# Key norms from the diagonal of the key-by-key products, in a hybrid decoder layer on 8 cores

## The chip, the cores and the metric

One Trainium2 chip; the kernel runs on its 8 cores at once, on two dies of four. The metric is the device time in microseconds (us) of the slowest core. Every core runs the same program on another eighth of the prompt's output and on one sample sequence. The engines of a core are TensorE (PE), VectorE (DVE), ScalarE (ACT), GpSimd (POOL) and SyncE (SP), which issues the DMAs.

## What is computed

One inference step of one layer: window attention, a gated delta rule and cross-attention to a memory on one input projection, then a gated merge and a SwiGLU block. The part that matters here is the delta rule's keys, cut from the reference:

```python
def _l2norm(x):
    return x * lax.rsqrt(jnp.sum(x * x, axis=-1, keepdims=True) + EPS)
...
k = _l2norm(k.reshape(Bsz, L, B_HEADS, B_DK))          # 4 heads of 128
...
decay = jnp.exp(jnp.where(tri, gcum[..., :, None] - gcum[..., None, :], -jnp.inf))
kb = kc * bc[..., None]
a = jnp.where(strict, jnp.einsum('nbhid,nbhjd->nbhij', kb, kc) * decay, 0.0)
rhs = jnp.concatenate([vc * bc[..., None], kb * jnp.exp(gcum)[..., None]], axis=-1)
sol = lax.linalg.triangular_solve(a + eye, rhs, ...)
...
S = S * exp(g_last) + einsum('bhck,bhcv->bhkv', k_i * exp(g_last - g_i), v_new)
```

All inputs and outputs are fp32.

## The kernel before

Every core recomputes the recurrent state over the 1024 tokens that end with its own 128, so the keys and values of eight chunks of 128 tokens (t = 0 to 7) are needed on each core. The order of the work is written out by hand in `schedule()`: one list of steps, which each engine walks in the same order, doing its share of each step. The engines are tied together by semaphores alone, and a wait blocks everything behind it on its engine. In PSUM, `claim(bank, name, count)` makes PE wait until the last holder of the bank was read.

The first 150 us run over four pairs of chunks (j = 0 to 3) and, within each, over eight projections `("kv", j, f)`: four key heads (f = 0 to 3), then four value heads. A `kv` unit is 24 matmuls of 128x260 (three products of high and low parts); DVE turns it into a convolution of four taps (lines 1370 and 1372) in `ykv`. `("conv", j, 0)` is ScalarE's Silu that writes the two key chunks `kt[:, 2j]` and `kt[:, 2j+1]`; `("conv", j, 1)` does the same for the values.

`("kn", t)` is the key norm. ScalarE squares the chunk into `sqk`; PE multiplies `sqk` with a matrix of ones (line 579, 128x512), so that every partition holds the sum; ScalarE takes Ln and Exp of it (`root`, line 1057), which gives 1/norm over the whole tile in `rkb`; DVE multiplies the chunk by it (line 1378).

`("par", ...)` and `("sums",)` form the decays from 36 columns a partition: `gc` (the running sum), `beta`, `eg`, `kdx`, `cb` (line 1407) and `bke`. `xs` splits the normalised x into a high part on ScalarE (`x_hi`, line 1031) and a low part on POOL (`x_lo`, line 361), which PE's `kv` units of the next pair need.

`("prep", t)` and `("pa", t)` build chunk t of the matrix `a`. POOL writes diagonal matrices of `cb` (`diagonal(t)`, line 1734, one chunk ahead); PE transposes the values (line 594), spreads the diagonals over all partitions (lines 598 and 599, bank 5) and forms the key-by-key products (line 602, bank 4, traced as line 497); ScalarE computes Relu of `gc` minus that row, then Exp of the negative (lines 1091 and 1093); DVE multiplies products and decay into `at` (line 1420); POOL cuts out the small diagonal blocks (line 1770).

After the eighth `prep`, at about 171 us, DVE runs `rope` (lines 1451 to 1459), normalises the memory rows (line 1345) and inverts the small blocks (lines 1432 and 1433), while PE goes through the remaining projections with weights that come through a ring of six DMA buffers (`landed`). The DMAs of the ring wait for counts of `gemm` and `panel`. From there to the end (chunk recurrence, merge, SwiGLU) the change touches two small products in `rope`, the scales of two exponents in `kq`, and the numbers of some waits.

Of the kernel before, what the change touches and what calls it, by code (L numbers as in the profile page):

```python
# [6 lines left out]
F32 = mybir.dt.float32  # L7
# [9 lines left out]
P = 128  # L17
# [21 lines left out]
K_SEL = K_EPS + 2  # L39
K_FIRST = K_SEL + 8  # L40
K_MEAN, K_LE, K_GT, K_M32 = (K_FIRST + P * i for i in range(4))
K_COLS = K_FIRST + 4 * P

# [12 lines left out]
def constants():  # L56
# [12 lines left out]
    c[:, K_EPS], c[:, K_EPS + 1] = EPS, P * EPS  # L69
    half = 32  # L70
# [17 lines left out]
def schedule():  # L88
# [73 lines left out]
def build(nc, io):  # L162
# [29 lines left out]
    def flat(ap):  # L192
# [65 lines left out]
    ealog = sb("ealog", [P, BH])  # L258
    rd_lo, = before(("rd_lo", BH * P, F32R))
# [12 lines left out]
    cb_hi, cb_lo = part(cb_hi_, 0, 9, BH), cc[:, :, 0:BH]  # L272
    hp = lambda j: part(hpre, SLOT * j, KT, W0)
# [41 lines left out]
        silu sqk_ok kn_mm rk_ok kn_ok par_z par_e par_l par_g par_m par_x par_ok rd_ok kk_mm vt_mm rb_mm e_rd  # L315
# [155 lines left out]
    def _(pe):  # L471
# [55 lines left out]
        for step in steps:  # L527
# [1429 lines left out]
```

## Time and profile before

| | us |
|---|---|
| median of the three runs (524.96, 526.31, 596.91) | 526.31 |
| the profiled execution | 524.68 |
| its span, first to last instruction of the slowest core | 522.9 |

The profile is of one execution, told for the slowest core.

| engine | busy us | share of the span | instructions |
|---|---|---|---|
| PE | 487.2 | 93% | 4107 |
| DVE | 237.7 | 45% | 531 |
| ACT | 176.3 | 34% | 346 |
| POOL | 109.7 | 21% | 124 |

How to read it: the program has stages with different limits, so the shares say little on a single edit. What a stage waits for is read from the list of waits, and what sets its end from the chain of waits, which is followed back from the last instruction to what released each piece. The granted clock is the share of TensorE's full 2.4 GHz that the chip allowed; it has two levels, 1.00 and half of that (1.2 GHz), and a value between them is a mean over the stretch. Matmuls overlap, so the time that a group of them adds to PE is read from one start to the next.

### The profile page before, as it was taken

Reading aid. Unit: us, or ns where it says so; the run is one execution under the profiler, and the core shown is the slowest. Engines: PE = TensorE matmul, PEld = TensorE weight load, DVE = VectorE, ACT = ScalarE, POOL = GpSimd, SP = SyncE. Lnnn points to the kernel's source line nnn. Section 1 sums busy time; section 2 is a strip of 40 time slices with the busy share of each in tenths; the row PEclk is TensorE's granted clock in tenths of the full one; section 3 lists DMA queues with packets and bytes.
Section 4 is the critical chain, followed back from the end, with each engine's and each line's share of the span. In section 5 each row is a group of like instructions: output and inputs, shape, how many; then the busy total and the mean of one; then the engine's idle time right before and its main releaser. Section 6 shows DMA issues by size and latency. Waiting matters only on the chain.

```text
span 522.9 us, 9910 instructions; the slowest of 8 cores (519.2 to 522.9 us)
## 1 busy us (share of the span) xinstructions
PE 487.2 (93%) x4107; PEld 448.4 (86%) x4107; DVE 237.7 (45%) x531; ACT 176.3 (34%) x346; POOL 109.7 (21%) x124
## 2 busy tenths in 40 slices
PE   2689999999999999899899999999998999999995
PEld 1488988989999997548779899998998999999994
DVE  0477797666751896685313456532206111111002
ACT  2655846365566223523825112112012100000101
POOL 0193440335542690022000000001520000000001
PEclk9798999899999999799989999999998999999999
DMA  8972630002436684145628222136995999999991
GB/s 229 336 209 79 167 103 1 1 1 82 162 111 213 194 276 136 39 150 175 183 81 266 97 83 81 41 123 198 307 332 179 299 290 298 292 284 277 293 294 44
DMA packets 29788, 91.61 MB, mean 175 GB/s; under 512 B 3464, under 2 KB 8604, under 8 KB 29232
## 3 DMA queue, kind: packets, MB, share of 16 engines
q1 hardware_dynamic: 29600, 90.92, 55.9%
q8 instruction: 33, 0.54, 0.5%
q10 hardware_dynamic: 144, 0.05, 0.1%
q14 instruction: 11, 0.09, 0.1%
HBM read 88.61 MB, written 2.42 MB: 174 GB/s over the span
## 4 chain that ended last, share of the span: by engine, by line
PE 78%; DVE 9%; ACT 8%; issue 2%; DMA 2%; POOL 1%; SPq 0%; DVEq 0%; ACTq 0%
PE psum L492 40%; PE psum L573 14%; PE psum L497 6%; PE psum L627 3%; DVE tmp L1432 2%; ACT z L967 2%; DVE tmp L1433 2%; ACT big L967 2%; DMA kc<-in_k_const 2%; ACT L965 1%; ACT bT L967 1%; POOL x_lo L361 1%; PE psum L539 1%; PE psum L939 1%; PE psum L579 1%
## 5 line engine op out<-in xcount | busy, mean ns | idle before, releaser
L492 PE MATMUL psum<-hlast,ring 128*128 128x132 f32 (+2 forms) x672 | 86.0, 285 | 0.0
L492 PEld LDWEIGHTS psum<-hlast,ring 128*128 128x128 f32 x672 | 81.0, 191 | 2.8 <-issue 1.3
L492 PE MATMUL psum<-vb,ring 128*128 128x132 f32 x672 | 75.9, 276 | 0.0
L492 PEld LDWEIGHTS psum<-vb,ring 128*128 128x128 f32 x672 | 75.8, 190 | 0.0
L1372 DVE SCALAR_TENSOR_TENSOR z<-psum,vec,z 128x256 f32<-128x256 f32 x96 | 46.5, 484 | 3.4
L965 ACT ACT_TABLE_LOAD x26 | 33.4, 1283 | 41.3 <-DVE z L1372 16.0
L573 PE MATMUL psum<-x_lo,w_hi 128*128 128x260 f32 (+1 forms) x280 | 40.9, 291 | 0.6 <-POOL x_lo L361 0.6
L492 PE MATMUL psum<-at,ring 128*128 128x132 f32 x352 | 39.8, 276 | 0.0
L492 PEld LDWEIGHTS psum<-at,ring 128*128 128x128 f32 x352 | 39.7, 190 | 0.0
L573 PEld LDWEIGHTS psum<-x_lo,w_hi 128*128 128x128 f32 x280 | 37.2, 195 | 1.3 <-POOL x_lo L361 0.8
L1708 DVE TENSOR_TENSOR big<-psum,rb 128x264 f32<-128x264 f32 x22 | 9.4, 432 | 59.2 <-PE psum L492 56.9
L573 PE MATMUL psum<-x_hi,w_hi 128*128 128x260 f32 x168 | 27.8, 309 | 5.2 <-ACT x_hi L967 5.2
L573 PEld LDWEIGHTS psum<-x_hi,w_hi 128*128 128x128 f32 x168 | 23.2, 199 | 9.2 <-ACT x_hi L967 6.0
L1822 POOL TENSOR_TENSOR kT<-kT 128x132 f32<-128x132 f32 x8 | 3.7, 462 | 126.3 <-DVE kT L1665 126.3
L1842 POOL TENSOR_TENSOR kT<-kT,vec 128x396 f32<-128x396 f32 (+1 forms) x6 | 4.6, 773 | 121.1 <-ACT big L967 112.2
L967 ACT ACTIVATE big<-big 128x132 f32<-128x132 f32 (+1 forms) x23 | 7.4, 326 | 63.6 <-DVE big L1708 63.6
L573 PE MATMUL psum<-x_hi,w_lo 128*128 128x260 f32 x192 | 28.7, 295 | 0.0
L573 PEld LDWEIGHTS psum<-x_hi,w_lo 128*128 128x128 f32 x192 | 26.7, 204 | 0.0
L967 ACT ACTIVATE tmp<-psum 128x128 f32<-128x128 f32 (+3 forms) x25 | 10.6, 425 | 46.1 <-PE psum L497 26.2
L1370 DVE TENSOR_SCALAR z<-psum,vec 128x256 f32<-128x256 f32 x32 | 15.3, 479 | 15.9 <-PE psum L573 15.9
L1750 POOL TENSOR_TENSOR w_lo<-kvw,w_hi 128x1024 fp32r<-128x1024 f32 x7 | 16.7, 2432 | 23.2 <-ACT w_hi L967 17.9
L1770 POOL TENSOR_TENSOR ac<-at,kc 32x128 f32<-32x128 f32 x32 | 14.2, 444 | 34.4 <-DVE at L1420 32.5
(364 smaller groups left out, 799.9 us busy)
## 6 DMA issues: line engine op xcount, KB each, us to landing
ring<-in_wp SPq DMA_DIRECT2D x130, 512.0 KB, 5.5
at<-in_xt SPq DMA_DIRECT2D x7, 512.0 KB, 11.7
kvw<-in_kvw SPq DMA_DIRECT2D x3, 1024.0 KB, 15.1
ring<-in_wp SPq DMA_DIRECT2D x8, 384.0 KB, 5.7
hpre<-in_xw SPq DMA_DIRECT2D x2, 1040.0 KB, 16.0
hlast<-in_xw SPq DMA_DIRECT2D x1, 1056.0 KB, 9.0
hpre<-in_xw SPq DMA_DIRECT2D x2, 520.0 KB, 6.7
kvw<-in_kvw SPq DMA_DIRECT2D x2, 512.0 KB, 9.5
```

Source lines behind the costliest of these rows:

```text
L492: mm = pe.matmul(out, ring[:, a % RING, P * b:P * b + P], rhs(k0 + i), start=(k0 + i == 0), stop=(k0 + i == last - 1))
L497: mm = pe.matmul(psum[0:rows, bank, off + w * h:off + w * h + w], lhs(h), rhs(h), start=True, stop=True)
L573: mm = pe.matmul(psum[:, bank_of(step), 0:width(j)], w, x, start=(i == k == 0), stop=(i == 2 and k == KT - 1))
L627: mm = pe.matmul(psum[:, bank_of(step + (s,)), :], memT[:, k, P * s:P * s + P], ring[:, (a + i) % RING, 512 * (k % 2):512 * (k % 2) + 512] ...
L965: act.preload_act_table_set(needs)
L967: op = act.activation(out, in_, func, **kw)
L1370: own(TS(ykv[:, f], rows[:, HALO:W0], convw[:, 4 + f, 3:4], None, ALU.mult))
L1372: op = STT(out=ykv[:, f], in0=rows[:, 1 + tap:1 + tap + 2 * P], scalar=convw[:, 4 + f, tap:tap + 1], in1=ykv[:, f], op0=ALU.mult, op1=ALU.add)
L1432: own(TT(u, a2[:, w:, j:w].to_broadcast([P, n, w]), xi[:, j:w, 0:w].to_broadcast([P, n, w]), ALU.mult))
L1433: own(TT(xi[:, w:, 0:w], xi[:, w:, 0:w], u, ALU.subtract))
L1750: op = pool.tensor_tensor(lo, whole, hi.bitcast(F32), ALU.subtract)
L1770: to(pool.tensor_tensor(ac[rows, BH * t:BH * t + BH], at[rows, t, :, rows], rep(m32[rows, rows], 32, BH, 32), ALU.mult), "ac_ok")
```

## The change

The `kn` steps go. The keys stay as the Silu left them. The key-by-key products of a chunk are formed earlier, in a step of their own (`kk`), in one of three PSUM banks; their diagonal is the squared norm of each key. DVE takes it out (product with the identity, then a reduction over 128 to four values a partition, `lnk`), ScalarE takes one small Ln. 1/norm of row and column then enter as half of that logarithm: on POOL (`with_norm`) into the two sides of the decay's exponent, which is now formed at twice its size and halved in the Exp (with a constant `CAP` so that the Relu's clip stays above the largest value), and on DVE as a factor on the per-token columns `kdx` and `bke` (in `rope`). The queries keep their norm; the waits of `qnorm`, `kq` and `as` are renumbered.

```diff
-    s += kv(0, 3) + [("ws", 6), ("dm", 1)] + kv(0, 4) + [("ws", 7), ("xn", 1), ("conv", 0, 0)] + kv(0, 5) + [("kn", 0)]
-    s += kv(0, 6) + [("ba", 1), ("xs", 1), ("kn", 1), ("st", 4)] + kv(0, 7) + ...
+    s += kv(0, 3) + [("ws", 6), ("dm", 1)] + kv(0, 4) + [("ws", 7), ("xn", 1), ("conv", 0, 0)] + kv(0, 5)
+    s += kv(0, 6) + [("ba", 1), ("xs", 1), ("st", 4)] + kv(0, 7) + ...
...
+    s += [("st", 9)] + kv(1, 7) + [("ba", 3), ("st", 10), ("rr", 4), ("kk", 0)]
+
+    s += kv(2, 0) + [("bt", 3), ("conv", 1, 1), ("par", 0)] + kv(2, 1) + [("xs", 3), ("kk", 1)] + kv(2, 2) + [("par", 1)] + kv(2, 3)
+    s += [("sums",), ("conv", 2, 0)] + kv(2, 4) + [("kk", 2)] + kv(2, 5) + [("prep", 0)] + kv(2, 6) + [("pa", 0)] + kv(2, 7) + [("kk", 3), ("prep", 1)]
+    s += kv(3, 0) + [("pa", 1), ("conv", 2, 1)] + kv(3, 1) + [("kk", 4), ("prep", 2)] + kv(3, 2) + [("pa", 2)] + kv(3, 3)
+    s += [("kk", 5), ("prep", 3), ("conv", 3, 0)] + kv(3, 4) + [("pa", 3)] + kv(3, 5) + [("kk", 6), ("prep", 4)] + kv(3, 6) + [("pa", 4)]
+    s += kv(3, 7) + [("kk", 7), ("prep", 5), ("conv", 3, 1)]
...
+    cb2, gc2, cbr, gcr = zz[:, :, 0:BH], zz[:, :, BH:], dd[:, :, 0:BH], dd[:, :, BH:]
+    kk_bank = lambda t: (3, 4, 7)[t % 3]
...
-            elif kind == "kn":                                            # PE
-                t = arg[0]
-                pe.wait_ge(sem["sqk_ok"], t + 1)
-                claim(3, "rk_ok", t + 1)
-                pe.matmul(psum[:, 3, :], ones, sqk, start=True, stop=True).then_inc(sem["kn_mm"], 1)
+            elif kind == "kk":
+                t = arg[0]
+                pe.wait_ge(sem["silu"], 2 * (t // 2) + 1)
+                if t == 2:
+                    pe.wait_ge(sem["par_ok"], 1)
+                claim(kk_bank(t), "at_ok", t + 1)
+                four(kk_bank(t), lambda h: kt[:, t, h], lambda h: kt[:, t, h], "kk_mm")
...
-                pe.wait_ge(sem["kn_ok"], t + 1)                           # PE, prep
-                claim(4, "at_ok", t + 1)
-                four(4, lambda h: kt[:, t, h], lambda h: kt[:, t, h], "kk_mm")
...
-                    fn(ACT.Square, sqk, flat(kt[:, 2 * j]), "sqk_ok")     # ACT, conv
...
-            elif kind == "kn":                                            # ACT
-                t = arg[0]
-                wait("kn_mm", t + 1)
-                if t > 0:
-                    wait("kn_ok", t)
-                root(rkb, psum[:, 3, :], "rk_ok")
-                if t % 2 == 0:
-                    fn(ACT.Square, sqk, flat(kt[:, t + 1]), "sqk_ok")
+            elif kind == "kk":
+                t = arg[0]
+                wait("nd_ok", t + 1)
+                fn(ACT.Ln, lnk[:, t, 1], lnk[:, t, 0], "nl_ok", bias=kc[:, K_EPS:K_EPS + 1])
+                if t == NT - 1:
+                    wait("nl_ok", NT)
+                    fn(ACT.Exp, ee[:, 0:NT, 0:BH], lnk[:, :, 1], "nr_ok", scale=-0.5)
...
-                wait("par_ok", 1)                                         # ACT, prep
+                wait("gr_ok", t + 1)
...
-                    fn(ACT.Relu, dec[:, h], psum[:, 5, P * h:P * h + P], ..., scale=-1.0, bias=gc[:, t, h:h + 1])
+                    fn(ACT.Relu, dec[:, h], psum[:, 5, P * h:P * h + P], ..., scale=-1.0, bias=gcr[:, t, h:h + 1])
                 wait("e_rd", t + 1)
-                fn(ACT.Exp, flat(dec), flat(dec), "e_ok", scale=-1.0)
+                fn(ACT.Exp, flat(dec), flat(dec), "e_ok", scale=-0.5, bias=cap)
...
-            elif kind == "kn":                                            # DVE
-                t = arg[0]
-                wait("rk_ok", t + 1)
-                to(TT(flat(kt[:, t]), flat(kt[:, t]), rkb, ALU.mult), "kn_ok")
+            elif kind == "kk":
+                t = arg[0]
+                wait("kk_mm", t + 1)
+                own(TT(heads(sqk), heads(psum[:, kk_bank(t)]), rep(ident, P, BH, P), ALU.mult))
+                to(dve.tensor_reduce(lnk[:, t, 0], heads(sqk), AX.X, ALU.add), "nd_ok")
...
-                own(dve.tensor_copy(cb_hi, cb[:]))                        # DVE, sums
-                own(TT(cb_lo, cb[:], cb_hi.bitcast(F32), ALU.subtract))
+                TS(cb2, cb[:], 2.0, None, ALU.mult)
+                TS(gc2, gc[:], 2.0, 2.0 * CAP, ALU.mult, ALU.add)
...
+                wait("nr_ok", 1)                                          # DVE, rope
+                wait("par_ok", 1)
+                TT(kdx[:, 0:NT], kdx[:, 0:NT], ee[:, 0:NT, 0:BH], ALU.mult)
+                own(TT(bke[:, 0:NT], bke[:, 0:NT], ee[:, 0:NT, 0:BH], ALU.mult))
...
+        def with_norm(t):                                                 # POOL
+
+            wait("nl_ok", t + 1)
+            to(pool.tensor_tensor(gcr[:, t], gc2[:, t], lnk[:, t, 1], ALU.add), "gr_ok")
+            own(pool.tensor_tensor(cbr[:, t], cb2[:, t], lnk[:, t, 1], ALU.subtract))
+            own(pool.tensor_copy(cb_hi[:, t], cbr[:, t]))
+            own(pool.tensor_tensor(cb_lo[:, t], cbr[:, t], cb_hi[:, t].bitcast(F32), ALU.subtract))
...
-            elif kind == "par":
+            elif kind == "sums":
                 wait("par_ok", 1)
+                with_norm(0)
+                with_norm(1)
                 diagonal(0)
+            elif kind == "kk" and arg[0] > 1:
+                with_norm(arg[0])
```

## Rows read from the trace of the kernel before

**Rows 1.** The cores: span, mean granted TensorE clock.
```profile
core 1: 522.9 us, clock 0.972
...
core 6: 522.7 us, clock 0.976
```

**Rows 2.** Busy time by stretch, core 1: us; PE, PEld, DVE, ACT, POOL; clock.
```profile
128.00:136.00 8.00, 8.00 (x67) 7.91 (x67) 5.29 (x13) 3.40 (x8) 4.03 (x8) 1.00 0.40 135
```

**Rows 3.** What PE waited for, 36 to 175 us: total, times, longest.
```profile
PE psum L579 <- ACT z L967: 1.0, 3, 0.4
PE psum L573 <- POOL x_lo L361: 0.6, 1, 0.6
PE psum L585 <- DVE gg L1401: 0.6, 1, 0.6
```

**Rows 4.** The chain of waits that ended last: start, duration, what.
```profile
46.86 0.87 PE psum L579 x2
...
50.92 1.84 ACT x_hi L967
52.82 5.64 POOL x_lo L361 x4
58.50 4.09 PE psum L573 x32
...
146.44 1.12 PE psum L579 x2
...
171.24 1.15 ACT z L967 x4
...
210.53 2.44 PE psum L652 x8
```

**Rows 5.** Timeline of DVE: start, duration, line, operation, out<-in, shapes, count.
```profile
46.00 3.25 DVE L1345 SCALAR_TENSOR_TENSOR hpre<-hpre,vec,psum 128x260 f32<-128x260 f32 x8
```

**Rows 6.** Busy time by stretch around `kv(2,3)`: core 1, then core 6.
```profile
97.50:102.00 4.50, 4.50 (x26) 4.50 (x26) 2.08 (x5) 0.62 (x7) 3.46 (x3) 0.62 0.01 4
...
97.50:102.00 4.50, 4.50 (x38) 4.33 (x38) 3.35 (x8) 0.62 (x7) 4.50 (x4) 1.00 0.01 4
```

**Rows 7.** Timeline around `sums` and `kv(2,4)`: PE, DVE, POOL.
```profile
101.98 1.12 PE L573 MATMUL psum<-x_hi,w_hi 128*128 128x260 f32 x8
...
104.85 1.12 PE L573 MATMUL psum<-x_hi,w_hi 128*128 128x260 f32 x8
...
105.09 0.20 DVE L1410 TENSOR_TENSOR bke<-beta,eg 128x36 f32<-128x36 f32 x1
...
105.37 1.04 POOL L1734 TENSOR_TENSOR rd_hi<-kc,cb_hi 128x512 fp32r<-128x512 f32 x1 [4.40 <-DVE bke L1410]
```

**Rows 8.** Small operations on POOL, grouped by line: busy us, mean ns.
```profile
L1817 POOL TENSOR_TENSOR ac<-kc,cb 4x16 f32<-4x16 f32 x1 | 0.5, 483 | 0.0
...
L1827 POOL TENSOR_TENSOR ss<-vec 128x8 f32<-128x8 f32 x1 | 0.2, 204 | 0.0
```

**Rows 9.** Timeline: a small Ln, then one steady chunk (PE, DVE, ACT).
```profile
30.40 0.30 ACT L967 ACTIVATE rcol<-ss,kc 128x3 f32<-128x3 f32 x1
...
125.17 0.60 PE L594 MATMUL psum<-kc,tmp 128*128 128x128 f32 x4
...
127.39 0.68 DVE L1415 TENSOR_TENSOR vb<-psum,beta 128x512 f32<-128x512 f32 x1
...
132.80 0.60 PE L594 MATMUL psum<-kc,tmp 128*128 128x128 f32 x4
...
133.91 1.14 ACT L967 ACTIVATE z<-psum,gc 128x128 f32<-128x128 f32 x4 [4.54 <-PE psum L599]
...
135.73 1.28 ACT L965 ACT_TABLE_LOAD   x1
137.02 1.15 ACT L967 ACTIVATE kT<-z 128x512 f32<-128x512 f32 x2
```

**Rows 10.** One line's instructions on DVE: ns min/median/max, starts, shape.
```profile
L1672 DVE TENSOR_REDUCE ssb<-big x2: 605/607/609, 383.4 to 493.0; 128x132 f32<-128x396 f32 x2
```

More of the change, by code:

```diff
@@ L38 @@
 K_ID, K_ONE, K_EPS = 0, P, 2 * P
-K_SEL = K_EPS + 2
+K_CAP = K_EPS + 2
+K_SEL = K_CAP + 1
 K_FIRST = K_SEL + 8
@@ L97, in schedule @@
+    s += kv(0, 6) + [("ba", 1), ("xs", 1), ("st", 4)] + kv(0, 7) + [("bt", 1), ("st", 5), ("rr", 2), ("dg", 2)]
     s += kv(1, 0) + [("conv", 0, 1)] + kv(1, 1) + [("dm", 2), ("st", 6)] + kv(1, 2) + [("xn", 2), ("st", 7), ("st", 8), ("rr", 3)] + kv(1, 3)
-    s += [("dg", 3), ("xs", 2)] + kv(1, 4) + [("ba", 2), ("conv", 1, 0)] + kv(1, 5) + [("dm", 3), ("bt", 2), ("xn", 3), ("kn", 2)] + kv(1, 6)
-    s += [("kn", 3), ("st", 9)] + kv(1, 7) + [("ba", 3), ("st", 10), ("rr", 4)]
-    s += kv(2, 0) + [("bt", 3), ("conv", 1, 1), ("par", 0)] + kv(2, 1) + [("xs", 3)] + kv(2, 2) + [("par", 1)] + kv(2, 3) + [("sums",), ("conv", 2, 0)]
@@ L102, in schedule @@
-    s += kv(2, 4, 5) + [("prep", 0), ("kn", 4)] + kv(2, 6) + [("kn", 5), ("pa", 0)] + kv(2, 7) + [("prep", 1)]
-    s += kv(3, 0) + [("pa", 1), ("conv", 2, 1)] + kv(3, 1) + [("prep", 2)] + kv(3, 2) + [("pa", 2)] + kv(3, 3) + [("prep", 3), ("conv", 3, 0)]
-    s += kv(3, 4) + [("pa", 3)] + kv(3, 5) + [("prep", 4), ("kn", 6)] + kv(3, 6) + [("pa", 4), ("kn", 7)] + kv(3, 7) + [("prep", 5), ("conv", 3, 1)]
+    s += [("dg", 3), ("xs", 2)] + kv(1, 4) + [("ba", 2), ("conv", 1, 0)] + kv(1, 5) + [("dm", 3), ("bt", 2), ("xn", 3)] + kv(1, 6)
@@ L314, in build @@
         w3 w4 w5 panel gemm out0 out1 out2 init own_dve own_pool ss_ok rr_ok dg_ok n_mm xn_ok ba_mm ba_cp bt_mm
[L315 removed]
+        silu nd_ok nl_ok nr_ok gr_ok kn_mm rk_ok kn_ok par_z par_e par_l par_g par_m par_x par_ok rd_ok kk_mm vt_mm rb_mm e_rd
         e_ok vb_ok at_ok ac_ok wz_ok wc_ok xc_ok we_ok xe_ok xe2_ok vtk_ok tail_ok qcv qsl rope_ok as_mm as_d as_m as_e as_n
@@ L1039, in _ @@
                         fn(ACT.Silu, kt[:, 2 * j + t], rows[:, t], "silu" if t else None)
-                    wait("silu", 2 * j + 1)
-                    if j > 0:
-                        wait("kn_mm", 2 * j)
-                    fn(ACT.Square, sqk, flat(kt[:, 2 * j]), "sqk_ok")
                 else:
@@ L1090, in _ @@
                 for h in range(BH):
-                    fn(ACT.Relu, dec[:, h], psum[:, 5, P * h:P * h + P], "e_rd" if h == BH - 1 else None, scale=-1.0, bias=gc[:, t, h:h + 1])
+                    fn(ACT.Relu, dec[:, h], psum[:, 5, P * h:P * h + P], "e_rd" if h == BH - 1 else None, scale=-1.0, bias=gcr[:, t, h:h + 1])
                 wait("e_rd", t + 1)
-                fn(ACT.Exp, flat(dec), flat(dec), "e_ok", scale=-1.0)
+                fn(ACT.Exp, flat(dec), flat(dec), "e_ok", scale=-0.5, bias=cap)
             elif kind == "qa":
@@ L1142, in _ @@
                 wait("qsl", 1)
-                wait("kn_mm", NT)
+                wait("nd_ok", NT)
                 fn(ACT.Square, sqk, flat(qT[:]), "qsl")
@@ L1153, in _ @@
                 for h in range(BH):
-                    fn(ACT.Relu, dec[:, h], psum[:, 7, P * h:P * h + P], "kq_e" if h == BH - 1 else None, scale=-1.0, bias=gc[:, NT - 1, h:h + 1])
-                wait("kn_ok", 9)
+                    fn(ACT.Relu, dec[:, h], psum[:, 7, P * h:P * h + P], "kq_e" if h == BH - 1 else None, scale=-2.0, bias=gcr[:, NT - 1, h:h + 1])
+                wait("kn_ok", 1)
                 fn(ACT.Exp, rkb, psum[:, 7, :], "kq_e")
                 wait("kq_e", 1)
-                fn(ACT.Exp, flat(dec), flat(dec), "kq_e", scale=-1.0)
+                fn(ACT.Exp, flat(dec), flat(dec), "kq_e", scale=-0.5, bias=cap)
             elif kind == "asoft":
@@ L1460, in _ @@
             elif kind == "qnorm":
-                wait("rk_ok", 9)
+                wait("rk_ok", 1)
                 wait("qsl", 1)
@@ L1478, in _ @@
                 if g == 0:
-                    wait("kn_mm", 9)
+                    wait("kn_mm", 1)
                     wait("qsl", 2)
```

14 lines of the change are left out of this document (8 added, 6 removed).

## The prediction

> **What bounds the kernel now.** I read the views from the outside in. First the spans of the cores: core 1, the slowest, sets the time with 522.9 us, and core 6 is 0.2 us behind it [rows 1]. Then the stretch in which the change sits, which runs from about 45 us (first `kn`) to 171 us (last `prep`). The table by stretch shows for 128 to 136 us a TensorE (PE) that is busy for all of 8.00 us at full clock, while VectorE (DVE) has 5.29, ScalarE (ACT) 3.40 and GpSimd (POOL) 4.03 us of work [rows 2]. The list of what PE waited for between 36 and 175 us holds only four lines; the three that the change can touch are 1.0 us for ScalarE ahead of three `kn`, 0.6 us for the low rows of x, 0.6 us for `gg` [rows 3]. So here PE is the bound, and an edit counts by what PE no longer issues and by what PE newly waits for. Last, the chain of waits: it passes from PE's final `prep` through ScalarE's four Relus at 171.24 to DVE's rope and inversion, and comes back to PE at 210.53 [rows 4]. Whatever moves that last `prep` moves the whole rest.
>
> **What PE loses.** Each `kn` is one 128x512 fp32 product with ones, two passes. The chain has the first at 0.87 us (46.86) and the last at 1.12 us (146.44) [rows 4]. Five stand without a wait (about 0.92 each), three behind one (1.12 each, and 1.0 for the waits [rows 3]): 4.6 + 3.4 + 1.0 = 9.0; since passes overlap their neighbours a little I take 8.9 us. The `kk` products are the same four matmuls as before, only in another place, so they cost nothing extra. ScalarE loses eight Squares, Lns and Exps, DVE eight 128x512 products. Both are worth nothing by themselves, since neither bounds the stretch [rows 2].
>
> **Where part of it comes back, early.** PE's third group of `kv(1,0)` starts at 58.50, behind POOL's low rows (52.82, 5.64 us) and ScalarE's x_hi copy (50.92), which in turn stood behind the first `kn`'s root [rows 4]. Without that root the copy waits for DVE's normalised x instead, which ends at 46.00 + 3.25 = 49.25 [rows 5]. The copy then starts 1.6 us earlier, while PE arrives two `kn`, 1.85 us, earlier: it keeps 1.6 of that. Cost +0.25 us.
>
> Next, `par`. PE waits 0.6 us for `gg` [rows 3]; `kk 1` (512 columns in all like a `kn`, so 0.9 us of PE work, which has to be done anyway) now stands ahead of it, and DVE's small operations of `par` still start at the same conv, so that wait goes: −0.6 us. On core 1 PE then runs 4.5 us at a granted 0.62 of full clock, which is (1 − 0.62) x 4.5 = 1.7 us lost; core 6 goes through the same step at 1.00 [rows 6] and still ends at 522.7 [rows 1]. So one core's escape from the dip does not set the chip's time, and I count no gain for it.
>
> **The first chunks.** `kk 2` waits for `par_ok`. PE starts `kv(2,4)` at 101.98, needs 2.87 for it and is through at 104.85; DVE's last small sum ends at 105.09 + 0.20 [rows 7]. Behind that wait stands all of PE. DVE swaps two of six small operations for two others of the same size: +0.4 us. On POOL, before `diagonal(0)` (which started at 105.37 and takes two times 1.04), eight small operations are inserted (`with_norm` 0 and 1). The trace has no 128x4 operation there. From below it bounds one by 0.20 us (128x8), from above by 0.48 us (4x16) [rows 8]. I take 0.20, as the 128x8 is nearest in form, and 0.2 us for the waits between them: 1.0 us for one `with_norm`. PE wants the diagonal after `kk 2`, `kv(2,5)` and four overlapping transposes (0.4) [rows 9], at about 105.3 + 0.9 + 2.9 + 0.4 = 109.5; it is there at 105.4 + 2.0 + 2.1 = 109.5. I put in +0.2 us; at 0.48 us an operation it is 2.15 us.
>
> **The steady chunk.** Let 0 be the end of the second `kv` unit. PE's slot is 132.80 − 125.17 = 7.63 us [rows 9]. DVE ends its conv at 2.2 (127.39) [rows 9]. Then the new work stands ahead of `vb`: a product with the identity, 0.68 us as L1415, same shape and also from PSUM [rows 9]; and a reduction of 128x512 to 4, which the trace lacks. 396 elements took 0.61 us [rows 10], so it is 0.61 at least and, in proportion, 0.79 at most; I take 0.65, because the row's input is strided and this one is not. DVE gains 8 x (0.68 + 0.65 − 0.69) = 5 us in all, 5.29 + 1.33 = 6.6 of 8.00 us in the stretch above [rows 2]: still not the bound. ScalarE's Ln starts at 3.55 and takes 0.30 (128x3 with a bias) [rows 9]; before the change its Relus started right behind PE's `rb` product. Queued behind this wait are the Relus and the Exp (133.91 to the load at 135.73) [rows 9], so the decay is there at 5.7 instead of some 3.7. Who waits? DVE's `pa`, which comes after the next conv at 6.9: covered. In three chunks (`kk` 2, 4, 6) a Silu ran before, and the table load of 1.28 us [rows 9] falls ahead of the Ln: the decay is there at 7.05, `pa` ends at 7.75, and `kk 5`, whose bank is freed by that `pa`, wants to start at 7.63: +0.15 us. For chunk 0 the slot is longer and hides it.
>
> `kk 6` needs the Silu of `conv(3,0)`, which ScalarE runs behind the later Exp: load and Silu take 135.73 to 138.17 [rows 9], so 5.75 + 2.45 = 8.2 against PE at 7.63: +0.55 us. This wait in turn covers the bank of `kk 7`. POOL: `with_norm` starts at 3.9 (5.2 with a load) and the next diagonal is ready at 5.2 + 1.0 + 2.1 = 8.3; PE wants it at 7.63 + 0.9 + 0.4 = 8.95. Hidden; up to 1.7 us per `with_norm`.
>
> **Behind it.** DVE gets two 128x32 products in `rope`, on the chain; the nearest row is 0.20 us (128x36) [rows 7]: +0.4 us with a wait between them. The final Exp of the roots (128x32) and all of `kq` keep or hide their cost. No DMA is added; the ring's loads follow the counts of `gemm` and `panel` and move with PE.
>
> **Sum.** −8.9 − 0.6 + 0.25 + 0.4 + 0.2 + 0.15 + 0.55 + 0.4 = −7.55 us, so 524.68 − 7.55 = 517.1 us for an execution like the profiled one. The runs shown are 524.96 and 526.31 (596.91 lies far off and is left aside), on average 0.95 above it: 518.1 us.
>
> **Rivals.** (1) *The new chain lags, and the clock drops behind a wait.* Small POOL operations at 0.48 us make `with_norm` 2.1: 2.15 instead of 0.2 at `prep 0` and 0.4 at `prep 3`; a reduction of 0.79 adds 0.15 in each of two chunks; a half-clock stretch costs 1.7 [rows 6]. With two such stretches −7.55 + 2.35 + 0.3 + 3.4 = −1.5: 519.5 to 524 us. For it: on core 1 a wait of 0.6 us amid tiny products was enough. Against: the three waits ahead of `kn` [rows 3] are as long together, and PE is at full clock through 128 to 136 us [rows 2]. (2) *Slower: POOL becomes the bound.* With `with_norm` at w us, PE waits 2w − 2.05 at `prep 0`, w − 1.7 and w − 2.25 in the chunks with a load, w − 3.0 in three others; this eats the 7.55 us from w = 3.2 on, that is 0.75 us an operation, against 0.48 for the dearest row [rows 8]. At 1.0 us an operation: 531 to 533 us. (3) *More comes through:* no new wait shows and the slowest core has no half-clock stretch: −8.9 − 0.6 + 0.25 + 0.4 − 1.7 = −10.55: 515.1 us. (4) *The products go but nothing arrives,* because PE's lead is lost in a wait that I don't see ahead of 171 us: 524 to 527. Against: PE was busy throughout [rows 2]. (5) *A table load holds ScalarE twice its row.* Then `kk 5` waits 1.4 and `kk 6` 1.85 us, −5.0 in all: 520.6 us. Against: the load at 135.73 ends at 137.01 and the Silu starts at 137.02 [rows 9]. The Trainium skill, "ScalarE: Activation LUTs", section "What ACT_TABLE_LOAD costs", speaks for this rival: it gives about 1.28 us for the load and as much again, 1.38 us, for a drain, on every switch. The trace agrees with the load and shows no drain behind it.
>
> **Chances and range.** Forecast 0.60 (516 to 520), (1) 0.20, (2) 0.04, (3) 0.08, (4) 0.05, (5) 0.03. 515.0 to 523.5 takes in the forecast, most of (1), half of (3), and (5): about 0.85. Two per cent, about what a measurement of this kernel can tell from no change, means below 515.1 or above 536.1 on 525.6. Faster by that: half of (3) and a tail of the forecast, 0.08. Slower: the far part of (2), 0.03. Within: 0.89.
>
> **What would show it.** The `kn` products are gone before 150 us, and the last `prep` has its Relus near 163.3 instead of 171.24. PE's waits list: none for `gg`, one near 0.4 us at `kk 2`, one near 0.5 at `kk 6`, about 0.85 for the low rows. POOL's small operations near 0.2 us. The stretch from the last `prep` to the end is longer by 0.4 us and otherwise the same. Waits of over 1 us at `prep` for POOL, or ones before `kk` for DVE, would prove the chain wrong; a granted clock below 1 between 95 and 150 us would be rival 1.

## The result, and the profile after

| | before | after |
|---|---|---|
| median of the runs, us | 526.14 | 518.53 |
| the profiled execution, us | 524.68 | 517.54 |
| its span (slowest core), us | 522.9 (core 1) | 515.8 (core 4) |

The ratio of after to before is 0.987, with a 95% interval of 0.982 to 0.992. That is a gain of 1.3%, inside the 2% that the prediction called "within", and 0.4 us from its 518.1. The steps behind it are not all right: two of its costs came out 0.75 and 0.85 us dearer, and a third, the low rows of x, 0.6 us cheaper. One of the four runs of the kernel before, 596.91, is left out of the ratio as a slow one, and of `dve_beside_low_rows` below, whose runs were all slow on two cores, only what lies inside the stretch defined below is used, which every core ran at full clock.

The busy times of the engines, on the slowest core after the change (page, first part):

```profile
PE 477.2 (93%) x4091; PEld 441.9 (86%) x4091; DVE 242.8 (47%) x541; ACT 163.8 (32%) x331; POOL 116.1 (23%) x156
```

PE lost 10 us and sixteen instructions (eight products in two passes each), ScalarE 12.5 us; DVE gained the 5 us that the prediction had. What PE now waits for between 36 and 175 us, to be set beside [rows 3]:

```profile
PE psum L552 <- DVE dg L1333: 2.5, 1, 2.5
PE psum L506 <- DVE bke L1415: 0.4, 1, 0.4
PE psum L582 <- POOL x_lo L370: 0.3, 1, 0.3
PE psum L506 <- ACT kT L976: 0.2, 1, 0.2
```

The first line is not of the change: it lies ahead of 45 us and seven of the eight cores had it before as well. `gg` is gone; the waits of `kk 2` (`bke`, 0.4) and `kk 6` (`kT`, 0.2) are new; the low rows of x fell from 0.6 to 0.3. By this list the early products cost PE 0.6 us in new waits. They cost 2.8 in all, as the experiments show: some waits are missing from the list, and 0.85 of the 2.8 is not a wait.

The end of the stretch, in the chain of waits, against 171.24 in [rows 4]:

```profile
163.64 1.15 ACT z L976 x4
...
203.24 2.97 PE psum L661 x10
```

The start of the work varies by 5 to 6 us from core to core (`kv(0,5)` starts at 40.0 to 45.0 us before, at 38.6 to 44.7 after), so I compare by distances inside a core. From the start of `kv(0,5)` to the first Relu of the last `prep` (**the stretch**, below) it was 125.93 us before (median of eight cores) and is 118.97 after: −6.96. From there to the first product of `mv` it was 46.24 and is 46.60: +0.36, the two small products in `rope`. From there to the end nothing changed (305.46 and 305.30). Two of the eight cores, 1 and 4, had 1.5 us more in the stretch before (127.4), all of it in `kv(2,3)` at a granted clock of 0.62 [rows 6]; core 1 was the slowest. After, no core has that.

### The profile page after: what moved, and what is told of

Its sections match the earlier page's. It is cut to its first block, busy times and chain, and to the rows that moved or that the text cites. A ratio compares the mean times of both kernels' runs of the same rounds, so it can differ in the third digit from the quotient of the medians.

```text
span 515.8 us, 9896 instructions; the slowest of 8 cores (509.4 to 515.8 us)
## 1 busy us (share of the span) xinstructions
PE 477.2 (93%) x4091; PEld 441.9 (86%) x4091; DVE 242.8 (47%) x541; ACT 163.8 (32%) x331; POOL 116.1 (23%) x156
## 4 chain that ended last, share of the span: by engine, by line
PE 76%; DVE 13%; ACT 6%; DMA 2%; issue 2%; POOL 1%; SPq 0%; DVEq 0%; ACTq 0%
PE psum L501 41%; PE psum L582 12%; PE psum L506 7%; PE psum L636 3%; DMA kc<-in_k_const 2%; DVE tmp L1437 2%; DVE tmp L1438 2%; DVE z L1375 2%; ACT big L976 2%; DVE hpre L1348 2%; PE psum L948 1%; ACT L974 1%; POOL x_lo L370 1%; ACT z L976 1%; PE psum L855 1%
## 5 line engine op out<-in xcount | busy, mean ns | idle before, releaser
L582 PE MATMUL psum<-x_lo,w_hi 128*128 128x260 f32 (+1 forms) x280 | 39.3, 284 | 0.4 <-POOL x_lo L370 0.3
L1863 POOL TENSOR_TENSOR kT<-kT,vec 128x396 f32<-128x396 f32 (+1 forms) x6 | 4.6, 773 | 121.1 <-ACT big L976 112.2
L582 PE MATMUL psum<-x_hi,w_lo 128*128 128x260 f32 x192 | 26.8, 282 | 0.0
L582 PEld LDWEIGHTS psum<-x_hi,w_lo 128*128 128x128 f32 x192 | 24.6, 188 | 0.0
L1791 POOL TENSOR_TENSOR ac<-at,kc 32x128 f32<-32x128 f32 x32 | 15.4, 480 | 14.9 <-DVE at L1425 13.0
```

The costliest lines, as they stand in the source:

```text
L582: mm = pe.matmul(psum[:, bank_of(step), 0:width(j)], w, x, start=(i == k == 0), stop=(i == 2 and k == KT - 1))
L1791: to(pool.tensor_tensor(ac[rows, BH * t:BH * t + BH], at[rows, t, :, rows], rep(m32[rows, rows], 32, BH, 32), ALU.mult), "ac_ok")
```

## The experiments

Every run is told by its stretch (median of eight cores, or of those named), which agrees to some 0.05 us between cores that run it at the same clock. Three cores stand out: one in `kk_waits_early` and one in `changed_again` with 1.1 us more in `kv(1,5)`, where PE waits for `bas`, and one in `pa_later`, told there. "Unit" times are from the start of one `kv` unit to the next, with whatever stands between.

| kernel | stretch, us | unit that differs |
|---|---|---|
| before | 125.93 | |
| after | 118.97 | |
| no_norm | 118.48, with 1.52 at half clock in `kv(2,3)` | |
| ones_product_only | 123.33 (five cores; 1.5 more on three, in `kv(2,3)`) | |
| no_norm_kk_early | 118.74 | `kk 6` 0.27 less than after |
| prep_first | 117.41 | 7.63 a chunk |
| prep_first_diag | 117.48 | 7.63, `prep 1` 0.44 more |
| prep_first_filled | 119.20 | `kv(1,7)` to `kv(2,0)` 1.72 more |
| kk_waits_early | 120.42 | 0.48 more in each of three chunks |
| pa_later | 121.42 | 0.20, 0.20, 1.06, 1.06 more |
| dve_beside_low_rows | 119.43 | first unit of pair 1, 0.47 more |
| kk1_behind_par | 119.65 (five cores) | `kv(2,2)` |
| slow_norm | 128.03 | `prep 0` 4.66 more |
| changed_again | 118.97 | |

**What the norm had cost (no_norm, ones_product_only).** First the term of 8.9 us. One kernel leaves the key norm out, the other puts the eight ones products back alone.

```diff
-                claim(3, "rk_ok", t + 1)                                # all of kn goes: PE, ACT, DVE
-                pe.matmul(psum[:, 3, :], ones, sqk, start=True, stop=True).then_inc(sem["kn_mm"], 1)
...
-                        fn(ACT.Silu, kt[:, 2 * j + t], rows[:, t], "silu" if t else None)
+                        fn(ACT.Silu, kt[:, 2 * j + t], rows[:, t], "silu" if t else None, scale=0.03125)
# ones_product_only, on top: at the eight old places
+                pe.matmul(psum[:, 3, :], ones, kc[:, K_FIRST:K_FIRST + 4 * P], start=True, stop=True)
```

> Kernel before with the key norm left out altogether: no Squares, no ones products, no roots, no products with 1/norm on the keys (the keys are only scaled down in the Silu), the key-by-key products at their old place. What the norm cost in all: the prediction's term of 8.9 us, and about 0.35 us of the wait for the low rows, would give a stretch from kv(0,5) to the last prep's Relu of 125.9 - 9.2 = 116.7 us. If the ones products were worth less than their 0.92 us each (hidden beside their neighbours), it is longer: reckoned from the changed kernel, 118.97 less its bank waits (4 x 0.23), par_ok (0.37) and Silu (0.23) waits, plus the wait for gg (0.56): 118.0 us.

> The kernel without the key norm, with eight products of 128x512 fp32 with ones put back at the eight old places (fed with constants, no waits, results not used). If the products on TensorE are what the norm cost, as the prediction has it (0.92 us each): 7.4 us more than without, the rest of the 8.9 being waits. If the norm cost its time through the chain of ScalarE and VectorE: under 2 us more than without it.

Measured: 118.48 us without the norm on all eight cores, and here the busy table of one core (us, PE, PEld, DVE, ACT, POOL, clock) from the start of `kv(2,3)` to that of `kv(2,4)`:

```profile
92.60:97.10 4.50, 4.50 (x26) 4.50 (x25) 2.12 (x5) 0.63 (x7) 3.50 (x3) 0.62 0.01 4
97.10:100.00 2.90, 2.90 (x27) 2.90 (x26) 2.49 (x9) 0.56 (x1) 0.00 (x0) 1.00 0.00 0
```

The unit takes 4.50 us instead of 2.98 at a granted 0.62, behind the wait for `gg`, which stands in this kernel's list:

```profile
PE psum L585 <- DVE gg L1394: 0.6, 1, 0.6
```

Without that half-clock piece, which neither expectation had, the stretch is 118.48 − 1.52 = 116.96, against 116.7 and 118.0; only the correction tells the two apart. So the norm cost 125.93 − 116.96 = 8.97 us. 0.36 of it is the wait for the low rows (0.89 from start to start before, 0.53 here). The products alone, put back, make 123.33 − 116.96 = 6.37 us, and since with them the low rows aren't waited for at all (0.53 less), 6.90: 0.86 each. The rest of 8.61, 1.7 us, is the wait for ScalarE ahead of three of them: the three units that hold it take 0.55 to 0.64 us more before than here, so that a start-to-start count makes it dearer than the 1.0 us of the list. The term of 8.9 stands as 8.6: 6.9 of it were PE's own products, 1.7 the wait for ScalarE.

**What the new place costs (no_norm_kk_early).** The same kernel without the norm, with the key products at the early places of the changed kernel:

```diff
+            elif kind == "kk":                                          # PE, schedule as after
+                pe.wait_ge(sem["silu"], 2 * (t // 2) + 1)
+                if t == 2:
+                    pe.wait_ge(sem["par_ok"], 1)
+                claim(kk_bank(t), "at_ok", t + 1)
+                four(kk_bank(t), lambda h: kt[:, t, h], lambda h: kt[:, t, h], "kk_mm")
```

> The kernel without the key norm, with one more edit: the key-by-key products at the changed kernel's early places and in its three banks, and nothing of the new norm (no diagonal, no Ln, no small GpSimd operations, decay from the old columns). If the new place alone makes the slot of 7.86 us (pa stands behind the conv of the chunk's first projection on VectorE, so the bank comes back after TensorE arrives): slot 7.8 to 7.9, and the stretch is that of the changed kernel within 0.3 us of 118.9. If it is the lag of the new chain (diagonal, Ln, Relu, Exp, pa) that holds the bank: slot 7.63, stretch 117.4 to 117.8 us.

Measured: 118.74 us, chunk slots 7.79 to 7.86. So the place alone makes all but 0.23 us of the changed kernel's stretch, without diagonal, Ln or any small GpSimd operation. The lag of the new chain is hidden, apart from that 0.23 at `kk 6`. And without the chain PE stands at `kk 6` too for a `pa`, as in the chunks told next: on core 0 it ends at 134.03 us, and the first weight load follows at 134.15.

**Why a kk costs more in its place (prep_first, kk_waits_early, pa_later).** The chunk slot is 7.86 us after and was 7.63 [rows 9]. The first guess was a weight load that is no longer hidden: behind the short `kv` products it starts late, behind the 512 columns of `rb` it wouldn't. So kk was moved behind its `prep`:

```diff
-    s += ... kv(2, 4) + [("kk", 2)] + kv(2, 5) + [("prep", 0)] + kv(2, 6) + [("pa", 0)] + kv(2, 7) + [("kk", 3), ("prep", 1)]
+    s += ... kv(2, 4, 5) + [("kk", 2), ("prep", 0)] + kv(2, 6) + [("pa", 0)] + kv(2, 7) + [("prep", 1), ("kk", 3)]
...                                                                     # kk 4 to 7 in the same way
```

> Changed kernel, with the key products of a chunk put behind its prep (transposes, rb products) for kk 3 to 7, and kk 2 between kv(2,5) and prep 0. Measure: the stretch from the start of kv(0,5) to the first Relu of the last prep, 118.97 us on all eight cores of the changed kernel. Theory (in its new place, right behind the short products of a kv unit, the first fp32 weight load of kk is exposed, about 0.2 us a chunk; behind the 512-column rb products it is hidden): the chunk slot goes from 7.86 back to about 7.63, five chunks give 1.1, the wait for par_ok (0.37) and that of kk 6 for the Silu (0.23) go as well: 117.3 us, -1.7. Rival (the extra 0.2 us a chunk has nothing to do with the place, for instance another bank or the unscaled keys): only the two waits go, 118.4 us, slot 7.86.

117.41 us, slot 7.63, as that guess had it. But moving kk by 0.7 us also takes away any wait of up to 0.7 us. The next run left kk where it is and moved only its two wait instructions:

```diff
+                        if i == 2 and k == 4 and steps[at_step + 1] in [("kk", t) for t in (3, 4, 7)]:
+                            kk_waits(steps[at_step + 1][1])             # inside the kv unit ahead of kk
```

> Changed kernel, with the two wait instructions of kk 3, 4 and 7 issued four products earlier, inside the kv unit ahead of them; the products stay where they are. If the wait instructions ahead of kk hold back its first weight load: 0.2 us less in each of these three chunks, stretch from kv(0,5) to the last prep's Relu 118.97 to about 118.4. If the load itself, at this place, is what is exposed: no change, 118.9 to 119.0 us.

Both expectations failed: the stretch grew by 1.45 us, and the list of this kernel names a wait that the changed kernel's list doesn't have:

```profile
PE psum L590 <- DVE at L1431: 1.4, 3, 0.5
```

With the wait four products earlier, PE stood for `pa` in each of the three and did those four products only then: 0.48 us. So `pa` had been the holder all along, in a wait too short for the list. The timeline of one chunk after the change (start, duration, engine, line, operation; DVE, ScalarE and the weight loads) shows it:

```profile
118.83 0.68 DVE L1425 TENSOR_TENSOR at<-psum,z 128x512 f32<-128x512 f32 x1
...
119.63 0.97 PEld L506 LDWEIGHTS psum<-kT 128*128 128x128 f32 x8 [0.17 <-issue]
...
121.74 0.68 DVE L1382 TENSOR_TENSOR z<-psum,kc 128x512 f32<-128x512 f32 x1
...
122.46 0.69 DVE L1383 TENSOR_REDUCE lnk<-z 128x4 f32<-128x512 f32 x1
...
123.06 0.68 DVE L1420 TENSOR_TENSOR vb<-psum,beta 128x512 f32<-128x512 f32 x1
123.17 1.28 ACT L974 ACT_TABLE_LOAD   x1 [3.31 <-DVE lnk L1383]
...
124.46 0.30 ACT L976 ACTIVATE lnk<-lnk,kc 128x4 f32<-128x4 f32 x1
124.67 1.12 ACT L976 ACTIVATE z<-psum,dd 128x128 f32<-128x128 f32 x4
...
125.26 1.52 DVE L1375 SCALAR_TENSOR_TENSOR z<-psum,vec,z 128x256 f32<-128x256 f32 x3
...
125.82 0.73 ACT L976 ACTIVATE z<-z,kc 128x512 f32<-128x512 f32 x1
...
126.70 0.68 DVE L1425 TENSOR_TENSOR at<-psum,z 128x512 f32<-128x512 f32 x1
...
127.50 0.63 PEld L506 LDWEIGHTS psum<-kT 128*128 128x128 f32 x5 [0.19 <-issue]
```

`pa` ends at 119.51 and at 127.38; the first weight load of the next kk follows 0.12 us later both times, and the profile calls the gap "issue". The same 0.12 us stand at `kk 3` and `kk 7`, on all eight cores. `pa` starts the moment DVE's conv ends, with the Exp (125.82 + 0.73) ready 0.15 us earlier: what is late is DVE, which runs a whole unit behind PE. In `prep_first` the same three lines of the chunk are these:

```profile
119.12 0.68 DVE L1425 TENSOR_TENSOR at<-psum,z 128x512 f32<-128x512 f32 x1
...
120.48 0.39 PE L611 MATMUL psum<-rd_lo,ones_r 128*128 128x512 f32 x1
120.49 1.09 PEld L506 LDWEIGHTS psum<-kT 128*128 128x128 f32 x8
```

`pa` is through at 119.80, kk loads its weights at 120.49, under the `rb` product: 0.7 us to spare. To settle it, a copy was put ahead of `pa`:

```diff
                 wait("e_ok", t + 1)
+                if t < 5:
+                    dve.tensor_copy(rkb[:, 0:2 * P], kc[:, 0:2 * P])
                 to(TT(at[:, t], ...
```

> Changed kernel plus one copy of 128x256 on VectorE (result not used) ahead of pa 0 to 4. New theory, formed after moving the wait instructions forward cost 0.48 us in each of three chunks: kk is held by its PSUM bank, which pa of three chunks before reads last, 0.12 us before the first weight load of kk 3, 4, 5 and 7. Then each of kk 3, 4, 5 and 7 starts later by the whole length of the copy (0.2 to 0.4 us), kk 6 by what its Silu does not cover, and the stretch from kv(0,5) to the last prep's Relu goes from 118.97 to 119.8 to 120.8 us. Rival (an exposed weight load, the bank is free by chance just before): less than half of that, 118.9 to 119.3 us.

121.42 us. `kk 3` and `kk 4` come 0.20 us later, where the copy takes 0.28; `kk 5` and `kk 7` 1.06 us, where it takes 1.15, and the list now names the wait:

```profile
PE psum L506 <- DVE at L1427: 2.5, 4, 1.1
```

`pa` starts 0.20 and 1.07 us behind the start of its copy, so kk follows `pa` 1 to 1. The range given (to 120.8) was missed on the far side because the copy didn't always take 0.2 to 0.4 us; why, is told below. One core makes the test sharper: there the copy ahead of `pa 2` takes 0.28 us instead of 1.15, `kk 5` comes 0.20 later instead of 1.06, and the stretch is 120.60.

**The low rows of x (dve_beside_low_rows).** The prediction had their wait rise; it fell. Before, DVE's second key norm (two inputs in SBUF) ran while POOL made the low rows. A product of that kind was put back alone:

```diff
+            elif kind == "dv":                                          # DVE, between ba 1 and kv(0,7)
+                wait("silu", 1)
+                TT(rkb, flat(kt[:, 0]), flat(kt[:, 1]), ALU.mult)
```

> Changed kernel plus one product of two 128x512 tiles in SBUF on VectorE (its result is not used), at the place where the kernel before had its second key norm, while GpSimd works on the low rows of x. Theory (that product slows GpSimd beside it): one of the four GpSimd operations takes about 1.8 us instead of 1.31, all four 5.6 instead of 5.1, and TensorE's wait for x_lo goes from 0.27 to 0.7 to 0.8 us; stretch +0.5. Rival (GpSimd was slow there for another reason, for instance ScalarE's work on the norm): 1.31 and 0.27 stay.

As the theory had it. POOL's line in the changed kernel (ns min/median/max; the 1670 belongs to the next pair), then POOL's four operations, the added product and PE's wait in this one:

```profile
L370 POOL TENSOR_TENSOR x_lo<-hpre,x_hi x8: 1298/1309/1670, 52.1 to 76.1; 128x520 fp32r<-128x520 f32 x8
```

```profile
51.11 5.56 POOL L370 TENSOR_TENSOR x_lo<-hpre,x_hi 128x520 fp32r<-128x520 f32 x4 [7.82 <-ACT x_hi L976]
...
53.22 1.03 DVE L1380 TENSOR_TENSOR bT<-kT 128x512 f32<-128x512 f32 x1
...
56.72 1.21 PE L582 MATMUL psum<-x_lo,w_hi 128*128 128x260 f32 x8 [0.71 <-POOL x_lo L370]
```

Four operations take 5.56 us (5.64 before [rows 4], 5.11 after the change), and PE waits 0.71 instead of 0.27.

**The filler ahead of `par` (kk1_behind_par).**

```diff
-    s += ... kv(2, 1) + [("xs", 3), ("kk", 1)] + kv(2, 2) + [("par", 1)] + kv(2, 3)
+    s += ... kv(2, 1) + [("xs", 3)] + kv(2, 2) + [("par", 1), ("kk", 1)] + kv(2, 3)
```

> Changed kernel with kk 1 moved from ahead of kv(2,2) to behind par 1. If kk 1 as a filler is what removed the wait for gg: the wait comes back with about 0.5 us and the stretch from kv(0,5) to the last prep's Relu grows by 0.4 to 0.6 on cores at full clock; on one or two cores the granted clock may drop in kv(2,3) (1.5 us more there), as in the kernel before. If gg came earlier for another reason: no wait, stretch 118.9 to 119.1.

The wait for `gg` is back in the list with 0.6 us, and the stretch is 119.65 on five cores (+0.69). The other three, at 121.1 to 121.2, have 1.5 us more in `kv(2,2)` and `kv(2,3)`: the half-clock piece comes back with the wait. `kk 1` as a filler removed both. The other profiles agree: in the four kernels with the wait for `gg` (before, no_norm, ones_product_only and this one) 16 of 32 cores have a half-clock piece in `kv(2,2)` or `kv(2,3)`, in the ten without it none of 80.

**GpSimd's slack (slow_norm).** One of the four small operations done nine times:

```diff
-            own(pool.tensor_tensor(cbr[:, t], cb2[:, t], lnk[:, t, 1], ALU.subtract))
+            for _ in range(9):
+                own(pool.tensor_tensor(cbr[:, t], cb2[:, t], lnk[:, t, 1], ALU.subtract))
```

> Changed kernel with one of the four small GpSimd operations of each chunk's norm done nine times, so that the norm of a chunk takes w = 0.96 + 8 x 0.21 = 2.6 us instead of 0.96. By the prediction's rival 2 (TensorE waits 2w - 2.05 at prep 0, w - 1.7 and w - 2.25 in the chunks with a table load, nothing in the others): 3.15 + 0.9 + 0.35 = 4.4 us more, stretch 122.5 to 123.5, with waits for rd_lo at the rb product. If GpSimd has much more slack than that, as the missing wait in the changed kernel would allow: under 2 us more; if the chain has none, eight times 1.65: over 10 us more.

128.03 us, +9.06, twice the first figure. Nine of the operations take 2.44 us, so each costs 0.28 with its wait, not 0.21, and a chunk's norm takes w = 3.2 us. At 3.2 rival 2's formula gives 4.35 + 1.5 + 0.95 + 3 x 0.2 = 7.4 us. The rest is one more half-clock piece, behind the longest wait of this kernel. Its waits, and the busy table behind that wait:

```profile
PE psum L610 <- POOL rd_lo L1752: 6.2, 3, 4.0
```

```profile
111.30:116.20 4.90, 4.90 (x25) 4.85 (x24) 0.00 (x0) 1.87 (x5) 3.56 (x10) 0.53 0.00 0
```

`kv(2,6)` takes 4.84 us instead of 2.87, so 9.06 − 1.97 = 7.1 against 7.4. Without that piece the stretch is 126.06 us, against 125.93 before: the point of w = 3.2 from which the prediction had this rival eat the gain is about right. With it, the one execution timed took 530.2 us.

**A better version (changed_again, prep_first_diag, prep_first_filled).** `prep_first` gains 1.56 us in the stretch. In it, PE stood at the first `rb` for the diagonal, so that was built earlier too, and the changed kernel timed again beside it:

```diff
                 with_norm(0)
-                with_norm(1)
                 diagonal(0)
+                with_norm(1)
```

> The changed kernel itself, timed again beside the next one. Ratio to the kernel before 0.987 as measured first; stretch from kv(0,5) to the last prep's Relu 118.97 us.

> The version with the key products behind each prep, and with GpSimd's diagonal of chunk 0 built before the norm of chunk 1 instead of behind it. The version before it still stood 0.4 us at the first rb product, which starts 0.05 us after the second diagonal. If that diagonal is what it waits for, the 0.96 us of the second norm moved behind it take the wait away: stretch 117.41 to 116.9 to 117.0 us, and against the changed kernel's 118.97 about 2.0 us less, ratio to the kernel before about 0.983. Rival (the tail gives it back: in the version before, seven of eight cores ran parts of the tail at half the clock and lost 1.4 to 3.3 us there): stretch as said, but ratio 0.986 to 0.990.

The second edit only moved the wait to `prep 1` (117.48 us). And the time didn't follow the stretch: the changed kernel had 519.76 us (ratio 0.988, 0.986 to 0.990), the new one 519.88 (0.989, 0.987 to 0.991). The 1.5 us are given back in the tail, where no instruction differs: in the profiled run, from the first product of `mv` to the end, three cores of the new version take 308.1 to 311.6 us and the other five 305.1 to 305.5. In the timed runs 30 of 48 core spans of the new version had a mean granted clock under 0.9735; of the changed kernel's, 4 of 40; of the kernel before's, 6 of 80. The last run puts 1.7 us of work whose result is not used at `kk 0`:

```diff
                 claim(kk_bank(t), "at_ok", t + 1)
+                if t == 0:
+                    pe.wait_ge(sem["k2_in"], 16)
+                    for _ in range(2):
+                        pe.matmul(psum[:, 3, :], ones, kc[:, K_FIRST:K_FIRST + 4 * P], start=True, stop=True)
```

> The version with the key products behind each prep and the early diagonal, plus two 128x512 fp32 products with ones ahead of kk 0 (results not used) that put back 1.7 us of TensorE work, so that everything behind them comes as late as in the changed kernel. The version without them gained 1.5 us in the stretch and nothing in time: 30 of 48 core spans had a mean granted clock under 0.9735, against 4 of 40 in the changed kernel, with half-clock pieces some 43 and 75 us behind the start of the last memory projection. If the clock follows the moment at which the tail is reached, counted from the work before kk 0: stretch 119.1 to 119.3, under 20 per cent of the cores below 0.9735, time 519.5 to 520.5. If it follows the new order of the work itself: stretch as said, half of the cores or more below 0.9735, time 521 to 522.

Stretch 119.20, 1 of 32 core spans under 0.9735, 518.87 us (0.989, 0.985 to 0.992). Two more products, 1.7 us, and no more time. Spans and clocks of three cores of one die, first without the added products, then with them:

```profile
core 1: 514.6 us, clock 0.978
core 2: 519.6 us, clock 0.965
core 3: 516.9 us, clock 0.972
```

```profile
core 1: 510.8 us, clock 0.980
core 2: 513.3 us, clock 0.975
core 3: 516.5 us, clock 0.976
```

One place of the tail in both, PE's timeline on the slowest core: a wait for DVE, tiny products, then a panel of 128x132 products.

```profile
250.74 0.34 PE L506 MATMUL psum<-ac 4*4 4x4 f32 x8 [1.92 <-DVE tmp L1573]
...
251.36 1.91 PE L501 MATMUL psum<-hlast,ring 128*128 128x132 f32 x7
```

```profile
252.89 0.34 PE L506 MATMUL psum<-ac 4*4 4x4 f32 x8 [1.94 <-DVE tmp L1577]
...
253.43 2.07 PE L501 MATMUL psum<-hlast,ring 128*128 128x132 f32 x16
```

The same wait (1.92 and 1.94 us) is followed by 7 products in 1.91 us in the one and by 16 in 2.07 in the other; from the tiny products on, the granted clock is 0.56 over 2.56 us in the one and 1.00 over 2.71 in the other. What these runs show: whether the clock drops behind this wait goes with 1.7 us of work that lies some 165 us back. The two versions were timed on different chips; as the kernel before has 6 of 80 core spans under 0.9735 on the one and 2 of 48 on the other, the chip is an unlikely cause, but it is not excluded. Why the moment should matter stays open.

So no version here beats the changed kernel by more than these measurements can tell.

## Why the prediction was right, and where it was wrong

By its own terms, in us of the stretch (start to start, median of cores at full clock); the bank row comes from the units that hold `kk 3, 4, 5, 7`, less the 0.06 that the next unit gains:

| step | predicted | measured | from |
|---|---|---|---|
| `kn` products and their waits | −8.9 | −8.6 | before, no_norm |
| low rows of x | +0.25 | −0.36 | before, no_norm |
| `gg` | −0.6 | −0.75 | unit of `par`, before and after |
| `kk 2` and `prep 0` | +0.6 | +0.6 | units, after and no_norm |
| bank behind `pa` (only `kk 5`) | +0.15 | +0.9 | units of `kk 3, 4, 5, 7` |
| `kk 6` behind the Silu | +0.55 | +0.5 | its unit |
| place of the last kk ("nothing extra") | 0 | +0.85 | after, no_norm |
| sum | −7.95 | −6.86 | measured as a whole: −6.96 |
| `rope` | +0.4 | +0.36 | last Relu to `mv` |

**Right:** that PE bounds the stretch and the norm costs it nearly 9 us (8.6, forecast 8.9); the gone `gg`; the wait at `kk 2` (0.37, forecast 0.4); the size of the one at `kk 6`, though 0.3 of its 0.5 us would be spent behind `pa` even without the new chain (no_norm_kk_early); the tail unchanged but for `rope`. That the last Relus stand at 163.64, near the 163.3 forecast, says little: they begin at 157.5 to 163.6 on the eight cores, as the work starts earlier or later. Small GpSimd operations take 0.20 us, and `with_norm` 0.96 (1.0); here two of them and the diagonals, from 101.16 to 105.12, which let `rb` start at 105.41 with 0.3 us to spare:

```profile
102.12 0.20 POOL L1741 TENSOR_TENSOR dd<-zz,lnk 128x4 f32<-128x4 f32 x1
102.28 0.20 POOL L1742 TENSOR_TENSOR dd<-zz,lnk 128x4 f32<-128x4 f32 x1
102.54 0.19 POOL L1743 CAST cb_hi<-dd 128x4 fp32r<-128x4 f32 x1
102.81 0.20 POOL L1744 TENSOR_TENSOR cc<-dd,cb_hi 128x4 f32<-128x4 f32 x1
103.08 1.04 POOL L1751 TENSOR_TENSOR rd_hi<-kc,cb_hi 128x512 fp32r<-128x512 f32 x1
104.08 1.04 POOL L1751 TENSOR_TENSOR rd_lo<-kc,cc 128x512 fp32r<-128x512 f32 x1
```

The reduction takes 0.69, between the bounds of 0.61 and 0.79.

**Wrong, first step:** "DVE's `pa`, which comes after the next conv at 6.9: covered". 6.9 was the start of `pa`; the step compared a start with a need for an end. Its own 0.68 us and 0.12 us to PE make 7.7. And PE needs the bank before 7.63: that is where kk's first product would start, and its weight load would start with the last `kv` product, 0.12 us ahead (before, such a last product starts at 125.04, the next weight load at 125.06, its product at 125.17). That makes a wait of 0.2 us; 0.21 to 0.24 were measured. Only the chunk of `kk 5`, where a table load is in the chain, was followed through to `pa`'s end. In fact the table load is not what is late (the Exp is ready before the conv ends), and `kk 3, 4, 5` and `7` all wait: +0.9 us in place of +0.15. That the wait of `kk 6` "covers the bank of `kk 7`" failed with it: `kk 7` follows `pa 4` by the same 0.12 us.

**Wrong, second step:** "the same four matmuls as before, only in another place, so they cost nothing extra". Seven of the eight stay on the path. The eighth stood behind the last `rb`, beside the work of ScalarE and DVE that leads from the last Relu through `rope` and the inversion to PE's products at L652 (now L661), where PE waits anyway; now it stands ahead of it. That wait, before and after:

```profile
PE psum L652 <- ACT ac L967: 1.7, 1, 1.7
```

```profile
PE psum L661 <- ACT ac L976: 2.9, 1, 2.9
```

It is 1.7 us in no_norm too, and 2.6 to 2.8 in no_norm_kk_early, which moves the key products and leaves `rope` as it was, while the way from the last Relu to `mv` stays the same (medians 46.19 and 46.23 us). So PE now idles there for the 0.9 us in which it used to form the eighth chunk's products at no cost, and the stretch holds one chunk's products more. The size in the table, 0.85, is worked out from the units of the last three chunks.

**Wrong, third step:** the low rows. That the x_hi copy would start 1.6 us earlier was nearly right (1.54, counted from `kv(0,5)`). That POOL's 5.64 us would stay was not: with the key norm gone from DVE they take 5.11.

The two missed costs are 1.6 us, and the norm brought 0.3 less; the low rows and the dearer `gg` give 0.75 back. And the slowest core before was one with the half-clock piece of 1.5 us, for which no gain was counted since core 6 without it ended 0.2 us earlier; in the profiled pair the time fell by 7.14 us, close to the forecast 7.55. The forecast's number owes something to errors that cancel, and something to the luck of which core was slowest before.

**The rivals.** (1) The chain lags by 0.23 us only, and no half-clock piece shows in the stretch; kk1_behind_par and slow_norm show that one more wait of 0.6 us, or a longer norm, brings it back, at 1.5 to 2.0 us a piece (the prediction took 1.7). (2) Its formula gives 7.4 us where slow_norm measured 7.1, but w stays at 0.96. (3) Some of it came: that piece is gone from all cores. (4) Not so. (5) Each of the 26 loads takes 1.283 us, and the Ln starts 0.01 us behind the one at 123.17. The Trainium skill ("ScalarE: Activation LUTs", "What ACT_TABLE_LOAD costs") adds a drain of 1.38 us to each switch. It does not appear there.

## What to carry to other kernels

A PSUM bank is free when its last reader has ended and the word has reached PE, and that reader may run a whole unit behind PE on its engine: compare its end, plus some 0.12 us, with the moment at which PE could load the next weights, in every chunk and not only in the one with the longest chain. A gap that the profile puts down to "issue" and that follows another engine's end at a constant distance is a wait; moving only the wait instruction forward shows it. And when an operation moves, ask what it stood beside: work on the bounding engine that lay beside another engine's chain was free there.

## What was not expected of the hardware

**DVE and GpSimd hold each other up.** The copy of `pa_later` takes 0.28 us with no work on POOL and 1.15 us beside it. DVE's copies first, then the POOL operation beside the second:

```profile
117.96 0.28 DVE L1426 COPY bT<-kc 128x256 f32<-128x256 f32 x1
```

```profile
126.03 1.15 DVE L1426 COPY bT<-kc 128x256 f32<-128x256 f32 x1
```

```profile
125.99 1.04 POOL L1753 TENSOR_TENSOR rd_lo<-kc,cc 128x512 fp32r<-128x512 f32 x1
```

The copy starts 0.04 us behind POOL's operation and ends 0.15 us behind its end. On the one core that escaped, the copy starts 0.01 us behind POOL's operation and takes 0.28, and POOL's operation takes 1.20 us instead of 1.04. In the other direction, a POOL operation of 1.31 us took 1.83 beside DVE's product of two SBUF tiles in the kernel before, and 1.77 in dve_beside_low_rows. The Trainium skill, "SBUF — State Buffer", section "Who interferes with whom", has it that the two share a pair of ports that one instruction holds to its end, and that DVE claims it in a two-port mode or with two inputs in SBUF. The trace agrees: the copy that comes 0.04 us behind ends only when POOL's operation is over. In this kernel the change removed one such collision by chance, worth 0.4 us at the low rows.

**Small edits move the drops of the clock.** A wait of 0.6 us amid tiny products went with a piece at half of PE's 2.4 GHz on 16 of 32 cores, and none of 80 had that piece where the wait was gone. In the tail, the same wait of 1.9 us was followed by half clock in one version and by full clock in another that differs by 1.7 us of work far ahead of it. So 1.5 us saved in one stage brought nothing, and 1.7 us put back cost nothing. In a kernel whose tail holds waits of 2 us amid tiny products, a gain of this size is not to be counted before it is timed.
